# Forget-gate logits as eight more columns of the value products, with the log chain in token layout

**Trace summary.** How to read it: one execution, slowest core, us unless ns; L and a number is a source line. 1 busy time by engine, 2 the same in 40 slices (tenths; PEclk the granted TensorE clock), 3 DMA queues, 4 the chain that set the end, 5 groups by cost and what they waited for, 6 DMA issues and landing times.

```text
span 382.8 us, 4878 instructions; the slowest of 8 cores (380.2 to 382.8 us)
## 1 busy us (share of the span) xinstructions
PE 361.6 (94%) x1738; PEld 293.4 (77%) x1738; DVE 300.5 (78%) x349; ACT 255.6 (67%) x365; POOL 60.8 (16%) x60
## 2 busy tenths in 40 slices
PE   7799999999999879999999999998989999999993
PEld 7588878888888678988777777866777888888872
DVE  4745623845786977877799999999989998899893
ACT  3557623745545987867767897574779767777771
POOL 1557500000050440000233008000220000000001
PEclk9899999999999999999999999999999999999998
DMA  7999710740341486544859999999999999999601
GB/s 188 310 333 329 265 58 0 243 143 0 110 155 65 121 280 214 211 164 166 279 190 286 230 334 343 329 344 330 324 331 332 341 326 316 341 343 338 222 1 55
DMA packets 25544, 88.91 MB, mean 232 GB/s; under 512 B 3240, under 2 KB 3496, under 8 KB 25512
## 3 DMA queue, kind: packets, MB, share of 16 engines
q1 hardware_dynamic: 24368, 84.93, 68.2%
q10 hardware_dynamic: 1152, 3.67, 3.2%
HBM read 88.06 MB, written 0.52 MB: 231 GB/s over the span
## 4 chain that ended last, share of the span: by engine, by line
PE 55%; DVE 26%; ACT 7%; issue 7%; DMA 4%; POOL 0%; SPq 0%; DVEq 0%; POOLq 0%; ACTq 0%
DVE w_lo L987 12%; PE acc L1448 8%; PE acc L1454 8%; PE acc L1451 7%; PE acc L1502 4%; PE acc L1496 4%; PE acc L1499 4%; PE wide L1431 3%; PE wide L1430 3%; PE wide L1436 3%; PE turn_ps L1546 3%; DVE fk L1062 2%; ACT fk L846 2%; DMA x_in<-in_x_blocks 2%; ACT w_hi L768 2%
## 5 line engine op out<-in xcount | busy, mean ns | idle before, releaser
L987 DVE TENSOR_TENSOR w_lo<-raw,w_hi 128x1024 fp32r<-128x1024 f32 x54 | 68.3, 1282 | 12.8 <-ACT w_hi L768 12.4
L987 DVE TENSOR_TENSOR w_lo<-raw_keys,w_hi 128x1024 fp32r<-128x1024 f32 x49 | 63.4, 1318 | 4.2 <-ACT w_hi L768 3.5
L768 ACT ACTIVATE w_hi<-raw 128x1024 fp32r<-128x1024 f32 x56 | 57.6, 1055 | 4.4 <-DMA raw<-in_weights 4.3
L768 ACT ACTIVATE w_hi<-raw_keys 128x1024 fp32r<-128x1024 f32 x50 | 51.5, 1057 | 0.6 <-PE acc L1454 0.6
L987 DVE TENSOR_TENSOR w_lo<-raw_heads,w_hi 128x1024 fp32r<-128x1024 f32 x24 | 28.2, 1218 | 1.3 <-ACT w_hi L768 1.1
L1448 PE MATMUL acc<-w_hi,hT_hi 128*128 128x512 f32 x88 | 28.7, 407 | 0.0
L1454 PE MATMUL acc<-w_lo,hT_hi 128*128 128x512 f32 x88 | 27.7, 396 | 0.0
L1451 PE MATMUL acc<-w_hi,hT_lo 128*128 128x512 f32 x84 | 26.5, 396 | 0.0
L399 PE MATMUL acc<-xg,w_hi 128*128 128x512 f32 x64 | 25.6, 399 | 0.0
L401 PE MATMUL acc<-xg,w_lo 128*128 128x512 f32 x64 | 25.2, 394 | 0.0
L400 PE MATMUL acc<-xg,w_hi 128*128 128x512 f32 x64 | 25.1, 392 | 0.0
(11 more groups left out here) (240 smaller groups left out, 863.9 us busy)
## 6 DMA issues: line engine op xcount, KB each, us to landing
raw<-in_weights SPq DMA_DIRECT2D x56, 512.0 KB, 8.7
raw_keys<-in_weights SPq DMA_DIRECT2D x50, 512.0 KB, 17.4
raw_heads<-in_weights SPq DMA_DIRECT2D x24, 512.0 KB, 17.5
raw_tail<-in_weights SPq DMA_DIRECT2D x10, 512.0 KB, 17.0
raw<-in_x_rows SPq DMA_DIRECT2D x8, 512.0 KB, 13.1
x_in<-in_x_blocks SPq DMA_DIRECT2D x5, 512.0 KB, 14.4
x_in<-in_x_blocks SPq DMA_DIRECT2D x6, 256.0 KB, 9.5
gates<-in_b_branch ACTq DMA_DIRECT2D x3, 512.0 KB, 7.6
```

The costliest lines, as they stand in the source:

```text
L768: act.activation(out, in_, ACT.Copy).then_inc(signal, 1)
L987: dve.tensor_tensor(out, whole, f32(high), ALU.subtract).then_inc(signal, 1)
```

**Starting point.**

| what | value |
|---|---|
| median time of 3 runs | 385.09 us (384.83 to 385.22) |
| profiled execution, its own time | 384.63 us |
| its span on the slowest core (core 5) | 382.8 us |
| spans of the 8 cores | 380.2 to 382.8 us, granted TensorE clock 0.982 to 0.995 of full |
| TensorE busy | 361.6 us, 94% of the span |
| VectorE busy | 300.5 us, 78% |
| ScalarE busy | 255.6 us, 67% |
| TensorE in 54.5 to 64.1 us, 64.1 to 73.3 us and 73.3 to 118 us | busy 9.60, 9.20 and 44.70 us, all of each stretch |
| TensorE in 118 to 130 us, 130 to 200 us | busy 10.81 of 12.00 us, 66.69 of 70.00 us |
| DMA engines' busy share in 64.1 to 200 us, 200 to 290 us | 0.24 to 0.65, then 0.99 |

**Reference program.**

```python
h = rmsnorm(x, g_mix_pre[l])
z = h @ w_in[l]
(fq, fk, fv, flog, sq, sk, sv, mq, glog) = jnp.split(z, split_idx, axis=-1)   # fv: 512 columns, flog: 8
logf = jax.nn.log_sigmoid((flog + b_fgate[l]).astype(jnp.float32))
y_fox = fox_attention(fq, fk, fv, logf) @ w_o_fox[l]      # 8 heads x 64
#   in fox_attention: cum = cumsum(logf over tokens); score(q, k) += cum[q] - cum[k], causal softmax, then @ v
```

**Modification.** The eight logit columns are appended to the value product: the second half of the split value weights gets 8 more columns. The block of values is computed in two halves of 256 and 264 columns, each in its own PSUM bank, with the token block as the stationary operand for both halves. The bank pairs are `wide`, `turn_ps` and two `acc` banks in turn. The logits then come out as tokens x heads, one column group for each block. VectorE scales them into `z` block by block; bias, absolute value, exponential, logarithm and the final subtraction run on 128x64 tiles. TensorE then transposes the result in eight transposes into `turn_ps`, ahead of the third `fq` piece, and the scan reads it from there. The separate logit products and the 128x1024 tile for their weights are gone. The logit weights come by a DMA of their own on ScalarE's queue at the start.

```diff
@@ Plan.build
         for i in range(NB):
...
-            g = pair[i] if i < 2 else self.group()
+            if i % 3 == 2:
+                self.v_groups[i] = [self.group(), self.group()]
             if i >= 2:
-                self.add("v", i, g, tuple(fv))
-            self.add("v_keep", i, g)
+                self.add("v", i, tuple(fv))
+            self.add("v_keep", i)
...
             if i == NB - 1:
                 for w in range(4):
                     self.refill(w, lag=0)
-            if i >= NB - 2:
-                h, g = i - (NB - 2), self.group()
-                self.add("flog", h, g)
-                self.add("flog_keep", h, g)
-        for piece in self.pieces_of("own", "fq", 4, lambda g, w: [("q_keep", "fq", g, w)]):
+        self.add("forget_log")
+        for n, piece in enumerate(self.pieces_of("own", "fq", 4, lambda g, w: [("q_keep", "fq", g, w)])):
             self.put(piece)
+            if n == 1:
+                self.add("forget_turn")
         self.add("forget")
@@ helpers
+    def v_banks(i):
+
+        if i % 3 < 2:
+            return (wide, turn_ps)[i % 3][:]
+        first, last = sorted(g % ACC for g in plan.v_groups[i])
+        return acc[:, first:last + 1:last - first, :]
@@ ScalarE
+        flog_at = slice(*SMALL_EARLY["w_flog"])
+        act.dma_start(small_early[:, flog_at], d["small_early"][:, flog_at]).then_inc(flog_loaded, 16)
...
             elif kind == "v_keep":
...
+                if i % 3 < 2:
+                    copy(v_target(i, 0), v_result(i), v_hi_done, rstd[:, m:m + 1])
+                else:
+                    for half in range(2):
+                        last = act.activation(v_target(i, 0)[:, half, :, :], v_result(i)[:, half, :, :], ACT.Identity,
+                                              scale=rstd[:, m:m + 1])
+                    last.then_inc(v_hi_done, 1)
...
+            elif kind == "forget_log":
+                act.wait_ge(gate_dve, 1)
+                act.activation(z_log[:], z[:], ACT.Abs).then_inc(gate_act, 1)
+                act.wait_ge(gate_act, 1)
+                act.activation(z_log[:], z_log[:], ACT.Exp, scale=-1.0).then_inc(gate_act, 1)
+                act.wait_ge(gate_act, 2)
+                act.activation(z_log[:], z_log[:], ACT.Ln, bias=1.0).then_inc(gate_act, 1)
             elif kind == "forget":
 
-                act.wait_ge(rows_loaded, 32)
-                act.wait_ge(z_scaled, 2)
-                act.activation(f_zb[:], f_z[:], ACT.Identity, bias=f_bias[:, 0:1]).then_inc(gate_act, 1)
-                act.activation(f_low[:], f_z[:], ACT.Abs, bias=f_bias[:, 0:1]).then_inc(gate_act, 1)
-                act.wait_ge(gate_act, 2)
-                act.activation(f_low[:], f_low[:], ACT.Exp, scale=-1.0).then_inc(gate_act, 1)
-                act.wait_ge(gate_act, 3)
-                act.activation(f_low[:], f_low[:], ACT.Ln, bias=1.0).then_inc(gate_act, 1)
-                act.wait_ge(gate_dve, 3)
+                act.wait_ge(gate_dve, 4)
                 act.wait_ge(bias_cleared, 1)
                 copy(key_bias[0:HEADS, :], f_z[:], bias_hi_done)
@@ VectorE
             elif kind == "v_keep":
...
+                dve.tensor_scalar(z[:, m, :], v_banks(i)[:, 1, HALF // 2:HALF // 2 + FLOG], rstd[:, m:m + 1], None, ALU.mult)\
+                    .then_inc(z_kept, 1)
...
+            elif kind == "forget_log":
+                dve.wait_ge(rows_loaded, 32)
+                dve.wait_ge(z_kept, NB)
+                dve.tensor_tensor(z[:], z[:], f_bias[:].unsqueeze(1).to_broadcast([P, NB, HEADS]), ALU.add).then_inc(gate_dve, 1)
+                dve.wait_ge(gate_dve, 1)
+                dve.wait_ge(gate_act, 3)
+                dve.scalar_tensor_tensor(out=f_nat[:, 0:NB * HEADS].rearrange("p (m h) -> p m h", m=NB), in0=z[:], scalar=0.0,
+                                         in1=z_log[:], op0=ALU.min, op1=ALU.subtract).then_inc(gate_dve, 1)
             elif kind == "forget":
 
-                dve.wait_ge(rows_loaded, 32)
-                dve.wait_ge(gate_act, 4)
-                dve.scalar_tensor_tensor(out=f_z[:], in0=f_zb[:], scalar=0.0, in1=f_low[:],
-                                         op0=ALU.min, op1=ALU.subtract).then_inc(gate_dve, 1)
-                dve.wait_ge(gate_dve, 1)
-                dve.tensor_tensor_scan(cum[:], key_rows[:, 1, :], f_z[:], 0.0, ALU.mult, ALU.add).then_inc(gate_dve, 1)
-                dve.wait_ge(gate_dve, 2)
+                dve.wait_ge(f_turned, 1)
+                dve.tensor_tensor_scan(cum[:], key_rows[:, 1, :], turn_ps[0:HEADS, :, :].rearrange("p a n -> p (a n)"), 0.0,
+                                       ALU.mult, ALU.add).then_inc(gate_dve, 1)
+                dve.wait_ge(gate_dve, 3)
@@ TensorE
             elif kind == "v":
...
+                halves = [(v_banks(i)[:, half, 0:HALF // 2 + FLOG * half], slice(HALF // 2 * half, HALF // 2 * (half + 1) + FLOG * half))
+                          for half in range(2)]
                 for w in pieces:
...
-                    for k, cut in pairs:
-                        pe.matmul(bank(g), xg[:, m, 0, k, :], hi(w)[:, cut], start=(k == 0), stop=False)
+                    pe.wait_ge(wf_hi_done, 1)
+                    for k in (2 * w, 2 * w + 1):
+                        for out, cut in halves:
+                            pe.matmul(out, xg[:, m, 0, k, :], with_flog(w_hi, w)[:, k % 2, cut], start=(k == 0), stop=False)
...
-            elif kind == "flog":
-
-                h, g = a
-                acc_free(g)
-                pe.wait_ge(wf_ready, 2)
-                pe.wait_ge(x_lo_done, x_parts(NB - 1)[-1][0])
-                for k in range(KD):
-                    pe.matmul(by_block(g), wf[:, k, :], xg[:, 4 * h:4 * h + 4, 0, k, :], start=(k == 0), stop=False)
-                    mm = pe.matmul(by_block(g), wf[:, k, :], xg[:, 4 * h:4 * h + 4, 1, k, :], start=False,
-                                   stop=(k == KD - 1))
-                mm.then_inc(flog_done, 1)
+            elif kind == "forget_turn":
+
+                pe.wait_ge(v_kept, kept_blocks(NB - 1))
+                pe.wait_ge(gate_dve, 2)
+                for m in range(NB):
+                    mm = pe.transpose(turn_ps[:, m // 4, P * (m % 4):P * (m % 4 + 1)], f_nat[:, HEADS * m:HEADS * m + P], ident)
+                mm.then_inc(f_turned, 1)
...
+                else:
+                    pe.wait_ge(gate_dve, 3)
```

More of the change, by code:

```diff
@@ L50 @@
 PIECE = 1024
+FLOG = 8
+SLOT = PIECE + 2 * FLOG
 RAW_SLOTS = 5
@@ L166, in build @@
             self.add("x_scale", 2, part)
-        pair = [self.group() for _ in range(2)]
+        self.v_groups = {}
         for half in range(2):
@@ L177, in build @@
             for i, w in turns:
-                self.add("v", i, pair[i], (fv[w],))
+                self.add("v", i, (fv[w],))
         for i in range(1, 3):
@@ L443, in build_program @@
     raw = sb("raw", [P, RAW_SLOTS, PIECE])
-    w_hi, w_lo = (sb(n, [P, SPLIT_SLOTS, PIECE], F32R) for n in ("w_hi", "w_lo"))
+    w_hi, w_lo = (sb(n, [P, SPLIT_SLOTS, SLOT], F32R) for n in ("w_hi", "w_lo"))
     small = sb("small", [P, 408])
@@ L449, in build_program @@
     band_r = sb("band_r", [P, BAND_CHUNKS], F32R)
-    ones = sb("ones", [P, P])
-    root_diag = ones
     minus_half = sb("minus_half", [P, 1])
@@ L465, in build_program @@
     q_nat = sb("q_nat", [P, HALF], on=queries)
+    ones = q_nat[:, 0:P]
     fq_hi = sb("fq_hi", [P, HEADS, P], F32R, on=queries)
@@ L477, in build_program @@
     early = ExitStack()
-    wf = sb("w_flog_split", [P, KD, P], F32R, on=early)
     small_early = sb("small_early", [P, 448], on=early)
     const_early = lambda name: small_early[:, slice(*SMALL_EARLY[name])]
-    f_low, f_z, f_zb, cum = (sb(n, [HEADS, S], on=early) for n in ("f_low", "f_z", "f_zb", "cum"))
+    f_z, cum = (sb(n, [HEADS, S], on=early) for n in ("f_z", "cum"))
+    z, z_log = (sb(n, [P, NB, HEADS], on=early) for n in ("z", "z_log"))
+    f_nat = sb("f_nat", [P, NB * HEADS + P - HEADS], on=early)
     key_rows = sb("key_rows", [HEADS, 2, S], on=early)
-    f_bias = sb("f_bias", [HEADS, 1], on=early)
+    f_bias = sb("f_bias", [P, HEADS], on=early)
     early.close()
@@ L525, in build_program @@
     o_low = sb("o_low", [P, HALF], F32, "right", late)
+    root_diag = o_low[:, 0:P]
     sb("rest_of_rotation", [P, 2 * P], F32, "right", late)
@@ L565, in build_program @@
     rows_done = sem("rows_done")
-    wf_hi_done, wf_ready = sem("wf_hi_done"), sem("wf_ready")
-    flog_done, flog_low, z_scaled = (sem(n) for n in ("flog_done", "flog_low", "z_scaled"))
+    flog_loaded, wf_hi_done, wf_ready = sem("flog_loaded"), sem("wf_hi_done"), sem("wf_ready")
+    v_kept, z_kept, f_turned = (sem(n) for n in ("v_kept", "z_kept", "f_turned"))
     gate_act, gate_dve = sem("forget_act"), sem("forget_dve")
@@ L650, in by_block, with with_flog, split_target, split_source @@
         return bank(g).rearrange("p (m t) -> p m t", m=4)
+    def with_flog(tile, w):
```

(111 more changed lines are left out.)

4 lines of the change are left out of this document (removed).

**Forecast.** TensorE, busy without a gap from 49 us to the first score, was taken as the bound. Terms gave +1.0 us at the fq product's end, +1.3 clock, about -1.3 given back: net +1.0, 386.1 us, range 384.0 to 388.4.

**Outcome.** The kernel now needs 0.9% more time.

The changed kernel takes 388.5 us (median of 17 runs) against 385.17 us of the kernel before in the same comparison; the ratio is 1.009, 95% interval 1.0063 to 1.0116. It is slower by about 3.3 us. The profiled execution took 387.92 us; its spans are 381.3 to 386.1 us, with a clock of 0.973 to 0.986, where all cores had 380.2 to 382.8 us before. In some executions, whatever the kernel, the cores of one die are slower; the ratios leave these executions out and the medians contain them.

A forecast was written before the change was run, and what follows sets the result against it.

The forecast's parts named there:

- the sum: TensorE up to the end of the fq product: -7.4 + 0.7 + 1.0 + 0.6 + 5.5 + 0.6 = +1.0 us.
- the removed products: Two halves of the logit product on TensorE, 3.72 us each, drop out: 7.4 us in all.
- the low clock: A long idle stretch of TensorE may lower its clock: 1.3 us counted.
- The halved matmuls: Value matmuls in halves, 0.117 us per 256 columns, almost free; the eight extra columns cost 0.7 us.
- The wait before the transposes: TensorE waits about 5.5 us for the log chain, which stands behind four weight splits.
- What was given back: Earlier key bias shortens the key split backlog and removes the 1.19 us wait before the first score: about -1.3 us.
- The smaller terms: On TensorE: eight transposes about 1.0 us, longer wait for block 5's keep about 0.6, second fq piece's low part 0.6.
- The strongest way to the other side: The clock holds and the shorter VectorE backlog also removes waits in the first softmaxes: about 383.8 us.

The follow-up runs named there:

- both costs mended: The changed kernel without the forget bias load and with the eight transposes behind the fourth fq piece instead of the second: 383.5 us against 385.72 us, ratio 0.9969.

**Why the prediction had the direction and missed the size.**

The forecast was 386.1 us, range 384.0 to 388.4, slower more likely than not. Measured were 388.5 us, 0.9% more than before. The direction was right, the size was not, and one step was missing from the sum.

**Main cause.** The slowdown of 3.3 us is two costs that outweigh what the removed products give. The larger unforeseen one is the load of the forget bias, 32 bytes read from one address by all 128 partitions. Without it the changed kernel is 0.3% slower than the kernel before (interval 0.04 to 0.6%) and not 0.9%; added alone to the kernel before, it makes that 1.0% slower (389.23 against 385.22 us). The other is the wait of 5.39 us before the eight transposes of the logits, with the low clock behind it. With the transposes two pieces of the query product later, the kernel is level with the one before (1.0007). With both costs mended it is 0.3% faster (ratio 0.9969, interval 0.9942 to 0.9996; 383.5 against 385.72 us).

**The step that was missing: the bias load.** The sum had no term for the loads. The load changed from 8 numbers to 8 partitions into a broadcast to 128 partitions, ahead of the token rows in the same queue. On three of eight cores the DMA rate then nearly stops for 2 to 3 us at about 20 us, with a lowest rate of 2 to 22 GB/s. The second block of token rows comes late: its squares start at 27.4 us on the latest core, and at 25.3 us before the change. ScalarE takes the squares of these rows ahead of the keep of value block 0 (the copy that frees the block's PSUM banks), and so holds up that keep. TensorE waits for the banks before block 3, up to 3.50 us in the profile of the changed kernel, and has a granted clock of 0.80 over this wait and what follows it. Not every core has the hole, and some wait without having one (3.41 us on core 4). A late core also turned up without this load: with both costs mended, one core started block 6 at 53.6 us, where the changed kernel had 54.4 at most. So the times show the load's cost, and the way over the holes is the likely one but not shown core by core; the metric is the slowest of eight cores.

That the shared address matters was shown by pieces of the same size and number at the same place in the queue, read from 128 different addresses of another input. No core has a hole, and the ratio is 1.0025 (387.08 against 385.72 us), as without the load. The Trainium skill (DMA: Bandwidth & Descriptors, Specifications) names 512 bytes as the least transfer for line rate; by that rule alone both variants, with pieces of 32 bytes, would cost alike, and the measurement decides otherwise.

**The removed products: right.** The two logit products were priced at 7.4 us. From block 6 of the values to the first query piece the kernel takes 11.6 us instead of 18.8, which is 7.2 us with the dearer columns of two blocks in it.

**The halved matmuls: nearly right.** The halving was held to be almost free, and the eight extra columns were put at 0.7 us for all eight blocks. A block takes 5.76 us instead of 5.62, so both together are 1.1 us.

**The wait before the transposes: right; the low clock was undersized.** The forecast was a wait of 5.5 us, because the log chain stands behind four weight splits of 4.63 us in all on VectorE. It was 5.39 us. The clock was priced at 1.3 us. With 20 spare matmuls in the wait, the way from the first query piece to the first key product shrinks from 15.0 us (median; 14.5 to 15.8 over the cores) to 13.0 us, so the clock costs 2.0 us there. TensorE had been idle for 5.39 us, and the granted clock while the transposes ran was 0.50, the level of 1.2 GHz; it was 1.00 there with the wait filled. The Trainium skill (TensorE: Matmul & The Clock Gate, What's actually happening) says that a gate halves the array's clock after idleness and gives it back after activity; the trace agrees, with eight transposes in 1.59 us behind the wait and 0.82 us where it was filled.

**What was given back: undersized.** The forecast took off 1.3 us, for the wait of 1.19 us before the first score. That wait is gone indeed. So are others: on the slowest cores 0.35 us before the second score is gone and 2.24 us before the third became 1.03. From the first key product to the end it is 306.0 us instead of 309.5 (medians of the cores), 3.5 us less, and 4.0 us less between the slowest cores of the two profiles. It is not that a late start is made up for: the kernel before with the added load also starts late and still takes 309.4 us. That a shorter backlog on VectorE is the reason fits the forecast's argument and was not tested apart.

**The smaller terms: nearly right.** The wait for the keep of value block 5 grew from 0.75 to 1.60 us on every core; 0.6 us more were forecast. The eight transposes were put at 1.0 us and take 0.82 us at full clock. For the second query piece 0.6 us were counted; on the slowest core it starts 0.55 us late and loses 0.2 us more before its low part.

Some luck is in how close the other steps come together. Without the load the kernel is 0.3% slower than before, about 1.2 us, and the forecast said 1.0 us. But the clock was 0.7 us too cheap and the part given back 2.2 us too small, and these errors have opposite signs.

The strongest way to the other side, that the clock holds, did not happen by itself. Holding it by spare matmuls gained 2.0 us on TensorE up to the first key product, but the time shows almost none of it (ratio 1.0082 against 1.009). About 1.0 us reached the longest span, and the part of the time outside the spans grew from 1.8 to between 2.4 and 2.9 us in five of six executions; why it grew stays open.

**What to carry to other kernels.**

Price every load of the diff, also the one of four kilobytes: ask which large load stands behind it in the queue, and who waits for that one. Where the same few bytes go to all partitions, read them from different addresses; to keep them off the queue on which the start hangs would be another way, which was not tried here. When a product is removed, look at what it had been covering: here four weight splits and the log chain ran behind it, and putting the transposes two query pieces later was worth 0.8%.

**What the runs showed of the hardware that was not expected.**

- A load of 128 pieces of 32 bytes from one address made holes of 2 to 3 us (down to 2 GB/s) in the DMA rate of a core, on three or four cores of eight in each of the four kernels that have it. The kernel before has one load of this kind (the sinks), with dips to 108 GB/s; a second one ahead of it brought the holes. From 128 addresses pieces of the same size left no rate under 190 GB/s between 18 and 26 us. By what mechanism the shared address does this was not tried.
- Matmuls of 256 columns start 0.117 us apart with a weight load for each, half of the 0.234 us of 512 columns, so halving a matmul costs nearly nothing here.
- A wait of 2.59 us left the transposes at full clock on five cores and at the low one on three, in one and the same execution (1.07 and 1.94 us).
- With 20 spare matmuls in the program the time exceeded the longest span by 2.4 to 2.9 us in five of six executions, and by 1.75 to 1.93 us in the executions of all other kernels here. The cause was not looked for.
